# Sums over the partitions moved from matmuls with ones to GpSimd and VectorE, in a two-block transformer kernel

**Trace summary.** The page is one execution under the profiler, slowest core; times in us unless marked ns, Lnnn a source line. Parts: engine busy times, 40 slices in busy tenths (PEclk is TensorE's granted clock), DMA queues, the critical chain, the costliest instruction groups (busy, mean ns, idle before and its releaser), DMA issues.

```text
span 2001.0 us, 27242 instructions
## 1 busy us (share of the span) xinstructions
PE 1985.0 (99%) x11096; PEld 1659.4 (83%) x11096; DVE 1000.6 (50%) x1395; ACT 695.6 (35%) x1010; POOL 344.0 (17%) x199
## 2 busy tenths in 40 slices
PE   9999999999999999999999999999999999999998
PEld 7878888888888888889888888888877888888887
DVE  5468758338245326626725534642543664322335
ACT  6357653122124323315313212533433352222223
POOL 1000007849000001000585720000000200000000
PEclk9999999999999999999999999999999999999999
DMA  6211134544223232222453532222221223233231
GB/s 199 75 57 43 55 104 158 189 132 162 97 93 116 79 100 85 85 102 92 154 189 118 179 104 95 85 85 80 80 85 64 85 85 105 96 104 104 85 105 64
DMA packets 135033, 208.92 MB, mean 104 GB/s; under 512 B 6346, under 2 KB 105864, under 8 KB 134920
## 3 DMA queue, kind: packets, MB, share of 16 engines
q1 hardware_dynamic: 125952, 180.37, 27.9%
q0 software_dynamic: 6912, 25.17, 3.8%
q10 hardware_dynamic: 2056, 1.76, 0.3%
HBM read 205.18 MB, written 2.10 MB: 104 GB/s over the span
## 4 chain that ended last, share of the span: by engine, by line
PE 94%; DVE 3%; ACT 2%; issue 0%; ACTq 0%
PE ps L2156 28%; PE ps L2158 28%; PE ps L2157 28%; PE ps L2217 1%; PE ps L2609 1%; PE ps L2210 1%; PE ps L2209 1%; PE ps L2620 1%; PE ps L2744 1%; PE ps L2180 1%; PE ps L2842 1%; DVE m L1458 0%; PE ps L2598 0%; PE ps L2597 0%; ACT ps L756 0%
## 5 line engine op out<-in xcount | busy, mean ns | idle before, releaser
L1380 DVE TENSOR_TENSOR w_lo<-w_raw,w_hi 128x2048 fp32r<-128x2048 f32 x149 | 344.3, 2311 | 576.4 <-ACT w_hi L721 576.3
L2156 PE MATMUL ps<-x_hi,w_hi 128*128 128x512 f32 x1240 | 489.8, 395 | 0.3 <-DVE w_lo L1380 0.3
L2158 PE MATMUL ps<-x_hi,w_lo 128*128 128x512 f32 x1240 | 483.1, 390 | 0.0
L2157 PE MATMUL ps<-x_lo,w_hi 128*128 128x512 f32 x1240 | 483.0, 389 | 0.0
L721 ACT ACTIVATE w_hi<-w_raw 128x2048 fp32r<-128x2048 f32 x151 | 288.9, 1913 | 537.7 <-PE ps L2158 436.6
L2156 PEld LDWEIGHTS ps<-x_hi,w_hi 128*128 128x128 f32 x1240 | 233.2, 188 | 52.3 <-issue 4.9
L2158 PEld LDWEIGHTS ps<-x_hi,w_lo 128*128 128x128 f32 x1240 | 232.7, 188 | 49.0
L2157 PEld LDWEIGHTS ps<-x_lo,w_hi 128*128 128x128 f32 x1240 | 233.0, 188 | 46.8 <-issue 0.7
L2156 PE MATMUL ps<-w_hi,h_hi 128*128 128x512 f32 x688 | 268.2, 390 | 0.0
L2158 PE MATMUL ps<-w_hi,h_lo 128*128 128x512 f32 x688 | 267.7, 389 | 0.0
L2157 PE MATMUL ps<-w_lo,h_hi 128*128 128x512 f32 x688 | 267.7, 389 | 0.0
(11 more groups left out here) (410 smaller groups left out, 2643.0 us busy)
## 6 DMA issues: line engine op xcount, KB each, us to landing
w_raw<-in_ffn_w SPq DMA_DIRECT2D x64, 1024.0 KB, 5.4
ada_w<-in_w_ada POOLq DMA_DIRECT2D x48, 512.0 KB, 4.1
w_raw<-in_w_ffn_in SPq DMA_DIRECT2D x22, 1024.0 KB, 5.1
w_raw<-in_w_in SPq DMA_DIRECT2D x20, 1024.0 KB, 5.3
w_raw<-in_o_w_in SPq DMA_DIRECT2D x16, 1024.0 KB, 5.6
w_raw<-in_w_ffn_out SPq DMA_DIRECT2D x11, 1024.0 KB, 4.9
w_raw<-in_e_w_in SPq DMA_DIRECT2D x9, 1024.0 KB, 5.4
w_raw<-in_o_w_out SPq DMA_DIRECT2D x8, 1024.0 KB, 4.9
```

The lines of the kernel that those rows point to most:

```text
L1380: nc.vector.tensor_tensor(w_lo[:, slot, :], w_raw[:, slot, :], w_hi[:, slot, :].bitcast(F32), ALU.subtract).then_inc(w_lo_ready, 1)
L2156: nc.tensor.matmul(dst, a_hi, b_hi, start=start, stop=False)
L2157: nc.tensor.matmul(dst, a_hi, b_lo, start=False, stop=False)
L2158: return nc.tensor.matmul(dst, a_lo, b_hi, start=False, stop=stop_)
```

**Timings so far.**

- time, median of 3: 2003.89 us (2002.83 to 2003.89)
- span of the profiled execution: 2001.0 us, 27242 instructions
- its own time: among the three above, 1.8 to 2.9 us over its span
- TensorE matmuls busy: 1985.0 us (99%) x11096
- VectorE busy: 1000.6 us (50%) x1395
- ScalarE busy: 695.6 us (35%) x1010
- GpSimd busy: 344.0 us (17%) x199
- chain that ended last: PE 94%; DVE 3%; ACT 2%

**Task.**

```python
# second block: modulation (6 chunks of 1024), used as shift, scale and gate
mod = silu(c) @ w_ada + b_ada
sh1, sc1, g1, sh2, sc2, g2 = split(mod, 6)
h = rms_norm(x, norm_mix) * (1 + sc1) + sh1
x = x + g1 * token_mixer(h, ...)
h = rms_norm(x, norm_ffn) * (1 + sc2) + sh2
x = x + g2 * swiglu(h, ...)

# first block, second layer: mixer
h = gelu(x @ w_in); u, v = split(h)
v = layer_norm(v) * ln_g + ln_b
w_causal = where(tril, w_s, 0)                      # 8 groups of 128 x 128
mixed = einsum('gts,bnsgc->bntgc', w_causal, v) + b_s
y = (u * mixed) @ w_out
```

**Modification.** GpSimd now sums each chunk over the partitions with `partition_all_reduce`, which leaves the sum in all partitions. For a column chunk it then multiplies the result with the identity, block by block, and VectorE reduces it along the free axis into columns. For a gate chunk GpSimd adds the sum to the row itself. The second half of `ada_acc`, a second accumulator before, now holds the spread sum; so each all-reduce but the first of a layer waits until the columns of the chunk before are taken. The columns are all taken in the third up stage of each layer (`f0_up2`, `f1_up2`). The wait of GpSimd for TensorE ahead of a chunk is gone. The load of `w_s` now waits for the first gate row (`ada_rows`, 1), and the copies of `s_va` for the second. `w_sum` is an all-reduce of `w_st`. The matmuls with ones, the transposes of `ada_r` and the copies out of PSUM are gone.

```diff
--- before.py
+++ after.py
@@ -193,7 +193,6 @@
         h2_lo = place("h2_lo", [P, 12, SEQ], Y_ + 24, F32R)
         ada_w = place("ada_w", [P, 2, 1024], Y_ + 48)
         ada_acc = place("ada_acc", [P, 2, 1024], E_)
-        ada_r = place("ada_r", [P, 256], E_ + 8)
 
         e_t = place("e_t", [P, 8, SEQ], Y_)
         nq_s = place("nq_s", [P, 8, SEQ], Y_ + 16, F32R)
@@ -320,8 +319,8 @@
         mg_ready, upa_gated = sem("mg_ready"), sem("upa_gated")
         far_turned, far_ready = sem("far_turned"), sem("far_ready")
         ada_loaded = [sem("ada_loaded0"), sem("ada_loaded1")]
-        ada_rows, ada_turned = sem("ada_rows"), sem("ada_turned")
-        ada_sum, ada_mm, ada_mod, c_ready = sem("ada_sum"), sem("ada_mm"), sem("ada_mod"), sem("c_ready")
+        ada_rows, ada_spread, ada_mod, c_ready = sem("ada_rows"), sem("ada_spread"), sem("ada_mod"), sem("c_ready")
+        ws_summed = sem("ws_summed")
         h_ready, gate_used, y_value, y_hi_ready, cmp_loaded, cmp_x_ready, cmp_back = (sem(x) for x in (
             "h_ready", "gate_used", "y_value", "y_hi_ready", "cmp_loaded", "cmp_x_ready", "cmp_back"))
         final_done, stored = sem("final_done"), sem("stored")
@@ -391,15 +390,8 @@
         CONTINUED = ("f0_down1", "f0_down2", "f1_down1", "f1_down2", "g_down1")
         GOES_ON = ("f0_down0", "f0_down1", "f1_down0", "f1_down1", "g_down0")
 
-        ada_sum_at = {(0, 1): {1: (0, 0), 3: (1, 0)}, (0, 2): {1: (2, 0), 2: (2, 1)},
-                      (1, 1): {3: (3, 0)}, (1, 2): {0: (4, 0), 2: (5, 0), 3: (5, 1)}}
-        ada_turn_at = {(0, 1): {2: 0, 4: 1}, (1, 1): {4: 3}, (1, 2): {1: 4}}
-        ada_count = {(0, 0): 1, (1, 0): 2, (2, 0): 3, (2, 1): 4, (3, 0): 5, (4, 0): 6, (5, 0): 7, (5, 1): 8}
+        ada_taken_at = {(0, 2): {0: 0, 2: 1}, (1, 2): {0: 3, 2: 4}}
         ada_column = {0: 0, 1: 1, 3: 2, 4: 3}
-
-        def ada_bank(st, i):
-
-            return (st.unit + 2 * i + 3) % 4
 
         N_UNITS_E = [(it, t, half) for it in range(4) for t in (3, 1, 2, 0) for half in range(2)]
         N_N = len(N_UNITS_E)
@@ -660,8 +652,6 @@
             ada_n = [0, 0]
 
             def ada_chunk(cc):
-                if cc >= 2:
-                    pool.wait_ge(ada_mm, ada_count[cc - 2, 1 if cc - 2 in (2, 5) else 0])
                 for k in range(DK):
                     s = k % 2
                     pool.dma_start(ada_w[:, s, :], A["w_ada_2"][0, k * P:(k + 1) * P, cc * 1024:(cc + 1) * 1024])\
@@ -669,19 +659,30 @@
                     if k:
                         ada_use(cc, k - 1)
                 ada_use(cc, DK - 1)
+                total, spread = ada_acc[:, 0, :], ada_acc[:, 1, :]
+                if cc > 0 and cc != 3:
+                    pool.wait_ge(ada_mod, ada_column[cc - 1] + 1)
+                chain.link(nc.gpsimd.partition_all_reduce(spread, total, P, bass.bass_isa.ReduceOp.add))
+                if cc in (2, 5):
+                    row_ = g1_row if cc == 2 else g2_row
+                    add = nc.gpsimd.tensor_tensor(row_[:, :], row_[:, :], spread, ALU.add)
+                    chain.link(add)
+                    pool.sem_inc(ada_rows, 1)
+                    return
+                by_block = spread.rearrange("p (k c) -> p k c", c=P)
+                chain.link(nc.gpsimd.tensor_tensor(by_block, by_block, ident[:, :].unsqueeze(1).broadcast_to([P, DK, P]),
+                                                   ALU.mult))
+                pool.sem_inc(ada_spread, 1)
 
             def ada_use(cc, k):
                 s = k % 2
                 ada_n[s] += 16
                 pool.wait_ge(ada_loaded[s], ada_n[s])
                 if k == 0:
-                    chain.link(nc.gpsimd.tensor_scalar(ada_acc[:, cc % 2, :], ada_w[:, s, :], c_col[:, k:k + 1], None, ALU.mult))
+                    chain.link(nc.gpsimd.tensor_scalar(ada_acc[:, 0, :], ada_w[:, s, :], c_col[:, k:k + 1], None, ALU.mult))
                     return
                 chain.link(nc.gpsimd.tensor_scalar(ada_w[:, s, :], ada_w[:, s, :], c_col[:, k:k + 1], None, ALU.mult))
-                add = nc.gpsimd.tensor_tensor(ada_acc[:, cc % 2, :], ada_acc[:, cc % 2, :], ada_w[:, s, :], ALU.add)
-                chain.link(add)
-                if k == DK - 1:
-                    pool.sem_inc(ada_sum, 1)
+                chain.link(nc.gpsimd.tensor_tensor(ada_acc[:, 0, :], ada_acc[:, 0, :], ada_w[:, s, :], ALU.add))
 
             pool.wait_ge(c_ready, 1)
             for cc in range(3):
@@ -692,6 +693,10 @@
                 last_ = nc.gpsimd.affine_select(out=w_s[:, g, :], in_=w_s[:, g, :], compare_op=ALU.is_ge,
                                                 fill=0.0, base=0, pattern=[[-1, P]], channel_multiplier=1)
             last_.then_inc(s_masks, 1)
+            pool.wait_ge(ws_copied, 2)
+            chain.link(nc.gpsimd.partition_all_reduce(w_sum[:, :, :].rearrange("p g t -> p (g t)"),
+                                                      w_st[:, :, :].rearrange("p g t -> p (g t)"), P, bass.bass_isa.ReduceOp.add))
+            pool.sem_inc(ws_summed, 1)
             for t in range(NT):
                 pool.wait_ge(ln_stat, t + 1)
                 chain.link(nc.gpsimd.tensor_scalar(mv[:, t, 1:2], mv[:, t, 1:2], EPS, None, ALU.add))
@@ -1133,6 +1138,7 @@
                 mlp_up(l, 2)
                 splits_halved(f"f{l}_down2")
                 if l == 0:
+                    act.wait_ge(ada_rows, 1)
                     act.dma_start(w_s[:, :, :], A["o_w_s"][0].rearrange("g t s -> t g s")).then_inc(ws_loaded, 16)
                 post(first_pass + 2, e, True, {0: 4, 1: 12}[l], {0: 2, 1: 4}[l])
 
@@ -1169,11 +1175,6 @@
                         act.wait_ge(ws_mm, half + 1)
                         nc.scalar.activation(w_st[:, 4 * half:4 * half + 4, :].rearrange("p g t -> p (g t)"),
                                              ps[:, 4 + half, :], ACT.Copy).then_inc(ws_copied, 1)
-                if i == 4:
-                    for half in range(2):
-                        act.wait_ge(ws_mm, half + 3)
-                        nc.scalar.activation(w_sum[:, 4 * half:4 * half + 4, :].rearrange("p g t -> p (g t)"),
-                                             ps[:, 6 + half, :], ACT.Copy).then_inc(ws_copied, 1)
             st = S["o_u"]
             for i in range(st.count):
                 split_next(st, i, i, 0)
@@ -1230,6 +1231,7 @@
                 nc.scalar.activation(v_ab[:, :, 256 + P * x:256 + P * (x + 1)],
                                      ps[:, 4 + x, :].rearrange("p (r c) -> p r c", r=4), ACT.Copy).then_inc(far_ready, 1)
             split_next(S["s_va"], 1, 0, 0)
+            act.wait_ge(ada_rows, 2)
             keep_far(0)
             keep_far(1)
             split_next(S["s_va"], 2, 0, 1)
@@ -1755,38 +1757,27 @@
 
             def mlp_up(l, part):
                 st = S[f"f{l}_up{part}"]
-                sums, turns = ada_sum_at.get((l, part), {}), ada_turn_at.get((l, part), {})
+                columns = ada_taken_at.get((l, part), {})
                 for i in range(st.count):
                     if part or i > 1:
                         split_next(st, i, i)
                     for f in range(2):
-                        if f and i in turns:
-                            ada_columns(turns[i], ada_bank(st, i))
-                        if f and i in sums:
-                            ada_take(*sums[i], ada_bank(st, i))
+                        if f and i in columns:
+                            ada_columns(columns[i])
                         taken(st, i, f)
                         blk = slice(i * 2 + f, i * 2 + f + 1)
                         r = work[:, f:f + 1, :]
                         chain.link(nc.vector.tensor_tensor(r, r, r, ALU.mult))
                         two_parts(h2_hi[:, blk, :], h2_lo[:, blk, :], r).then_inc(h2_ready, 1)
 
-            def ada_take(cc, half, b_):
-
-                dve.wait_ge(ada_mm, ada_count[cc, half])
-                if cc in (2, 5):
-                    row_, cols_ = g1_row if cc == 2 else g2_row, slice(half * 512, half * 512 + 512)
-                    nc.vector.tensor_tensor(row_[:, cols_], row_[:, cols_], ps[:, b_, :], ALU.add).then_inc(ada_rows, 1)
-                    return
-                nc.vector.tensor_copy(ada_r[:, :], ps[:, b_, 0:256]).then_inc(ada_rows, 1)
-
-            def ada_columns(cc, b_):
+            def ada_columns(cc):
 
                 j = ada_column[cc]
-                dve.wait_ge(ada_turned, j + 1)
-                chain.link(nc.vector.tensor_tensor(
-                    col_mod[:, j, :].rearrange("p (c h) -> p c h", h=2),
-                    ps[:, b_, 0:256].rearrange("p (h c x) -> p c h x", h=2, x=32)[:, :, :, 0],
-                    b_ada_col[:, DK * cc:DK * cc + DK].rearrange("p (c h) -> p c h", h=2), ALU.add))
+                dve.wait_ge(ada_spread, j + 1)
+                chain.link(nc.vector.tensor_reduce(col_mod[:, j, :], ada_acc[:, 1, :].rearrange("p (k c) -> p k c", c=P),
```

(58 more changed lines are left out.)

**Outcome.** The kernel now needs 1.7% more time.

| | before | changed |
|---|---|---|
| time, median | 2003.89 us (2002.83 to 2004.51, 4 runs) | 2037.63 us (2037.03 to 2038.95, 4 runs) |
| span of the profiled execution | 2001.0 us | 2035.3 us |

The ratio is 1.0173, with a 95% interval from 1.0161 to 1.0185: the change makes the kernel slower by about 34 us.

The account below looks back on a forecast made before the run. TensorE, busy in nearly the whole span, was taken to set the time. 2003.9 - 8.5 (matmuls saved) + 34 (two all-reduces waited for) = about 2030 us, range 2008 to 2120; slower 0.88.

Parts of the forecast that it names:

- The main cause: First layer: ScalarE waits for GpSimd's gate row before loading w_s; norm and TensorE's transposes follow, end moves by about 2T.
- 626 us plus two all-reduces: GpSimd, first layer: time the first gate row is done, 626 + 2T, T being one all-reduce over 128x1024.
- the terms other than the all-reduces: GpSimd from near 563: masking multiply about 3 us, third chunk's loads and products 57.4 us, add 2.4 us.
- The price of an all-reduce: GpSimd, 128x1024: seven folding steps, each like a 2.4 us add, estimated 17 us; if a single pass, 2.4 us.
- The matmuls saved: TensorE: column sums 2.56, row sums 4.08 and mixing weights' matmuls 1.88 leave, together 8.5 us, and a few short transposes.
- the second layer's chunks have tens of microseconds of room: GpSimd's chunks in the second layer: tens of microseconds of room; no term for them in the sum.
- 247.7 us: Skill's figure for a partition reduction at 128x2048; half of it per all-reduce would give about 2243 us, shown by no run.

**Why the prediction was right, and where it was off.**

The forecast was slower, 2030 us in a range from 2008 to 2120; the kernel took 2037.6 us instead of 2003.9. The main cause is that ScalarE, whose instructions run in order, was made to wait for GpSimd's first gate row ahead of the load of `w_s`: TensorE stood 33.5 us for a norm that came behind it. Point by point:

**The main cause was foreseen.** The prediction said that ScalarE would stand in front of the load of `w_s` until GpSimd has the first gate row, and that the norm behind it in ScalarE's order, and TensorE's transposes, would wait. In the changed kernel ScalarE stood 36.0 us there and TensorE 33.5 us ahead of its transposes. It is shown by experiment from both ends: with that load issued by GpSimd instead, and GpSimd's work as late as before, the kernel took 2006.4 us; with the row made early (VectorE taking the first layer's two column chunks in the second up stage instead of the third) it took 2003.3 us, 34.4 us less than the changed kernel.

**Why the row was late.** Not the all-reduces as such, but the order: with one buffer for the spread sum, the second chunk's all-reduce stood 116 us idle until VectorE took the first columns, at 560.6, and the third chunk's 55 us of loads and products came after that. With the same all-reduces and the columns taken early, the row was ready at 544 instead of 653.8. The prediction had this chain; it put the row at 626 us plus two all-reduces, and the terms other than the all-reduces were some 4.6 us too large (the all-reduce started 2.2 us earlier, and the third chunk took 55.1 us instead of 57.4).

**The price of an all-reduce, estimated at 17 us, measured 19.3 us** from the instruction ahead of it to the add behind it, for a single one between other instructions. That the estimate (seven folding steps of 2.4 us) came near was luck: the all-reduce itself is 6.1 us, and the other 13 us are time ahead of it and behind it in which GpSimd waits for nothing that the trace shows. When the gate row's all-reduce was done twice in a row, the second added 6.2 us on GpSimd and 5.3 us to the kernel. The one that waited for its buffer had only 13.2 us from its start to the next instruction, since the time ahead of it passed during the wait. So two of them cost 32.5 us on the path, where 34 were put in.

**The matmuls saved were sized nearly right.** The prediction put them at 8.5 us and a few short transposes. With the waits gone (columns taken early in both layers) the kernel took 1993.1 us, 9.7 us under the kernel before, and TensorE's busy time was 9.7 us less. This is what the change is worth when nothing waits for it. But the prediction subtracted all of it from the time, and what lay ahead of the first transposes could not count there: in that run TensorE reached them 3.9 us earlier than before, and in the changed kernel it only waited that much longer for the norm. Some 5.8 us were left to gain behind them.

**The step that failed: "the second layer's chunks have tens of microseconds of room".** For the gate row itself that was so, but the prediction looked only at who waits for the result, not at what GpSimd works beside. The last chunk was moved next to the norms after the second layer's last down stage, where VectorE is on the path to TensorE, and there some of VectorE's instructions were stretched: a 128x256 subtraction from 0.42 to 4.76 us under an all-reduce, a 128x1024 product from 1.23 to 3.48 us. Against the kernel with only the first layer's columns early, taking the second layer's columns early too, which moved GpSimd's last chunk away from those norms, took 10.1 us off (2003.3 against 1993.1 us). 6.2 us of it are waits of TensorE; and the same matmuls were busy 4.4 us longer, most of it because the granted clock fell after TensorE had waited (in the changed kernel to 0.50, the lower of its two levels, 1.2 GHz).

**So the forecast was near by luck too.** Its sum was 34 us of waiting less 8.5 us of matmuls, 25.5 us. What happened was 29.7 us at the first transposes (669.0 instead of 639.3), some 5.8 us gained behind them, and the 10.1 us in the second layer that the prediction put at nothing: 34.0 us, where 33.7 were measured. TensorE's own account comes to the same. Its waits for VectorE grew by 39.5 us and its busy time shrank by 5.3, together 34.2 us, where the profiled spans differ by 34.3.

**How far rules carry.** The Trainium skill's GPSIMD Engine Reference (1, Specifications) states that GpSimd's interfaces to SBUF are shared with VectorE, with contention where VectorE's instruction reads two inputs from SBUF or works in a mode with two ports. The traces agree in part: beside the second layer's norms the sums `m + ps`, which read one input from PSUM, kept their 1.22 us; but one of the instructions that write `h` from `m` and `h`, both in SBUF, kept its 1.28 us too, while GpSimd multiplied. What decides which instruction is stretched stays open. For a `tensor_reduce` over the partitions at 128x2048 the Trainium skill's GPSIMD Engine Reference (3.2, Cross-partition) gives 247.7 us. That doesn't carry over to the all-reduce, 6.1 us at 128x1024; the measurement decides.

**What to carry to other kernels.**

Work moved to an idle engine is priced not by that engine's idle time but by what the move does to the order: a wait added in an in-order engine's queue holds up everything behind it, here a norm that TensorE needed, although the load behind the wait was in no hurry (in the kernel before, TensorE first read `w_s` 70 us after its load). Put such a wait right ahead of the first instruction that needs it, or give the issue to the engine that produces the data; and hand a single buffer back as soon as its contents are there. Then look at what the moved work runs beside: GpSimd's instructions can stretch VectorE's where they overlap, so its slots belong where VectorE has slack.

**What the runs showed of the hardware.**

- `partition_all_reduce` of 128x1024 f32 took 6.1 to 7.3 us in the records of these runs, but behind ordinary GpSimd instructions it had 5.7 to 7.7 us ahead of it, and ahead of ordinary ones 6.7 to 7.8 us behind it; two in a row had 0.1 us between them. What fills these times the traces don't show, and it wasn't tried.
- The time ahead can pass during a wait: the all-reduce that waited for its buffer started 0.2 us after VectorE's last copy (560.57 to 560.79).
- A 128x256 subtraction of VectorE with both inputs in SBUF lasted 4.76 us instead of 0.42 us under an all-reduce of GpSimd that had started 1.1 us before it and ended 1.3 us after it.
- It can go the other way: a product of VectorE that started together with an add of GpSimd kept its 1.23 us, and the add took 3.46 us instead of 2.40.
